# Decay sums of a chunked scan: one product of ones with a gated mask, instead of four products with a spread gate

### What is the reference?

```python
gc = jnp.cumsum(blk(g), axis=-1)            # sums of the log decays within a chunk
diff = gc[..., :, None] - gc[..., None, :]
decay = jnp.where(incl, jnp.exp(jnp.where(incl, diff, 0.0)), 0.0)
A = jnp.where(strict, jnp.einsum('nbhid,nbhjd->nbhij', kb, kc) * decay, 0.0)
Tinv = lax.linalg.triangular_solve(A + eye, ...)          # the chunk's inverse
...
o = (qi * jnp.exp(gi)[..., None]) @ S + att @ v_new
```

### Which lines change?

G is computed differently. Before, for each of 4 heads, the gate column `gg[:, c, d*4+h]`, spread over 128 columns, is the stationary matrix and the triangular mask the moving one: four products of 128 columns. After, GpSimd multiplies the mask by the gates of the four heads into `Ebc[d]` (128x512 float32), and TensorE multiplies a matrix of ones by it, in one product of 512 columns. `Ebc[d]` is later overwritten by the exponential, as before. The gate product of chunk s_ + 1 stands on GpSimd behind P0 of chunk s_, and that of chunk 0 at the start of the scan. ScalarE no longer waits for `kg` of the chunk before; GpSimd's gate product does.

```diff
@@ TensorE, g_decay
-                for h in range(4):
-                    x = pe.matmul(out=ps[:, h * 128:(h + 1) * 128], lhsT=gg[:, c, d * 4 + h:d * 4 + h + 1].to_broadcast([128, 128]),
-                                  rhs=masks[:, d, :], start=True, stop=True)
-                x.then_inc(*pe_gdn.up(("G",) + k))
+                w.wait_ge(*pool_gdn.at(*("mg",) + k))
+                pe.matmul(out=v4(ps), lhsT=masks[:, 0, 127:128].to_broadcast([128, 128]), rhs=Ebc[d], start=True,
+                          stop=True).then_inc(*pe_gdn.up(("G",) + k))
@@ ScalarE, g_decay
-                if s_ >= 1:
-                    w.wait_ge(*pool_gdn.at("kg", l, s_ - 1, d))
@@ GpSimd, end of g_decay, behind P0
+                if s_ < 7:
+                    g_terms(l, s_ + 1, d)
+                yield True
+
+            def g_terms(l, s_, d):
+                c = cd(s_, d)
+                if s_ >= 1:
+                    w.wait_ge(*pool_gdn.at("kg", l, s_ - 1, d))
+                pool.tensor_tensor(out=Ebc[d], in0=m4(masks[:, d, :]), in1=b4(gg[:, c, d * 4:d * 4 + 4]), op=ALU.mult).then_inc(
+                    *pool_gdn.up(("mg", l, s_, d)))
@@ GpSimd, gdn, ahead of the steps (behind the waits for tot and ekl)
+                for d in range(2):
+                    g_terms(l, 0, d)
```

### Where does the old version spend its time?

How to read it: one execution, slowest core, us unless ns; L and a number is a source line. 1 busy time by engine, 2 the same in 40 slices (tenths; PEclk the granted TensorE clock), 3 DMA queues, 4 the chain that set the end, 5 groups by cost and what they waited for, 6 DMA issues and landing times.

```text
span 1796.9 us, 29181 instructions; the slowest of 8 cores (1767.4 to 1796.9 us)
## 1 busy us (share of the span) xinstructions
PE 1456.5 (81%) x10242; PEld 958.1 (53%) x10324; DVE 978.9 (54%) x1599; ACT 715.3 (40%) x1324; POOL 446.2 (25%) x504
## 2 busy tenths in 40 slices
PE   0776789987899997877876768898959999968987
PEld 0543234564788887333343432355549898853433
DVE  0365683337466777223452758814466667742445
ACT  3467684542233332211233778745413332321210
POOL 0133010333535443000001430014243535420000
PEclk9998899998899999888988979999969999979999
DMA  9802744420000002354107031061000000062233
GB/s 218 110 21 34 92 49 66 56 25 13 1 13 14 25 24 42 65 71 71 24 1 127 21 63 24 4 94 24 13 12 1 25 5 21 25 101 34 49 65 117
DMA packets 92414, 83.50 MB, mean 46 GB/s; under 512 B 8048, under 2 KB 85872, under 8 KB 92272
## 3 DMA queue, kind: packets, MB, share of 16 engines
q0 software_dynamic: 65728, 58.04, 23.0%
q1 hardware_dynamic: 26544, 23.59, 4.4%
HBM read 128.90 MB, written 10.75 MB: 78 GB/s over the span
## 4 chain that ended last, share of the span: by engine, by line
PE 60%; DVE 11%; issue 9%; ACT 8%; DMA 8%; POOL 3%; DVEq 0%; ACTq 0%; POOLq 0%
PE pp L691 8%; PE pp L686 8%; PE pp L771 7%; ACT arena L938 4%; PE pp L434 4%; PE pp L766 4%; DMA wr<-w_in 4%; PE pp L516 3%; PE pp L781 3%; PE pp L563 3%; DMA wr<-w_mod 3%; DVE arena L1088 2%; PE ps L536 2%; DVE arena L1096 2%; PE pp L606 2%
## 5 line engine op out<-in xcount | busy, mean ns | idle before, releaser
L938 ACT ACTIVATE arena<-pp 128x1024 bf16<-128x1024 f32 x160 | 157.0, 1022 | 41.3 <-PE ps L536 41.2
L771 PE MATMUL pp<-hT,wr 128*128 128x512 bf16 x602 | 150.9, 392 | 25.1 <-DMA wr<-w_in 24.2
L1088 DVE TENSOR_TENSOR arena<-pp,arena 128x512 f32<-128x512 f32 (+2 forms) x125 | 81.8, 655 | 154.6 <-ACT arena L1069 147.6
L1088 DVE TENSOR_TENSOR wm<-twoI,pp 128x512 f32<-128x512 f32 x112 | 76.7, 685 | 143.1 <-PE pp L686 122.4
L1251 DVE RECIPROCAL scr<-ps 64x512 f32<-64x512 f32 x32 | 107.3, 3355 | 54.1 <-PE ps L536 53.4
L1027 ACT COPY arena<-pp 128x512 f32<-128x512 f32 x80 | 46.8, 585 | 224.0 <-PE pp L691 224.0
L1562 POOL DMA_DIRECT2D wr<-w_in x32 | 28.2, 887 | 393.4 <-PE pp L766 181.2
L516 PE MATMUL pp<-arena 100*128 100x512 bf16 x320 | 100.6, 398 | 29.8 <-ACT arena L938 27.2
L1069 ACT ACTIVATE arena<-pp 128x512 f32<-128x512 f32 x77 | 46.0, 597 | 180.7 <-PE pp L771 175.2
L691 PE MATMUL pp<-arena,wm 128*128 128x128 f32 x768 | 108.8, 285 | 10.7 <-DVE wm L1088 7.7
L771 PEld LDWEIGHTS pp<-hT,wr 128*128 128x128 bf16 x616 | 61.7, 100 | 102.7 <-issue 34.5
(11 more groups left out here) (310 smaller groups left out, 2946.3 us busy)
## 6 DMA issues: line engine op xcount, KB each, us to landing
wr<-w_in POOLq DMA_DIRECT2D x28, 1024.0 KB, 12.9
wm<-w_mod POOLq DMA_DIRECT2D x16, 512.0 KB, 5.5
wr<-w_br POOLq DMA_DIRECT2D x6, 1024.0 KB, 10.4
wr<-w_mod POOLq DMA_DIRECT2D x4, 1024.0 KB, 36.1
x<-xin SPq DMA_DIRECT2D x8, 512.0 KB, 18.4
wr<-w_o POOLq DMA_DIRECT2D x4, 1024.0 KB, 12.6
y<-x SPq DMA_DIRECT2D x8, 512.0 KB, 2.6
nckv<-arena SPq DMA_DIRECT2D x16, 128.0 KB, 1.7
```

The source lines that it names most:

```text
L771: x = pe.matmul(out=gl[:], lhsT=wgp[:, kc, (oc_ % 4) * 128:(oc_ % 4 + 1) * 128], rhs=hT[:, kc, hf * 512:(hf + 1) * 512], start=(kc == 0), ...
L938: act.activation(out=PT[idx % 2], in_=SP2.tile("S", l, idx)[:], func=AF.Exp, scale=SC).then_inc(*act_attn.up(("PT", l, idx)))
L1088: return dve.tensor_tensor(out=out, in0=in0, in1=in1, op=op)
```

### What were the times without the change?

| what | value |
|---|---|
| time, median of 3 runs | 1797.91 us (1797.07 to 1838.54) |
| profiled execution, time and span of its slowest core | 1798.61 us, 1796.9 us |
| busy share of the span: TensorE / VectorE / ScalarE / GpSimd | 81% / 54% / 40% / 25% |
| in the scan of the first layer (435 to 715 us): busy TensorE / VectorE / ScalarE / GpSimd | 245.45 / 187.74 / 87.94 / 125.23 us |
| in the scan of the second layer (1325 to 1595 us): the same | 240.45 / 181.35 / 85.46 / 122.17 us |
| granted clock of TensorE in these two stretches | 0.95 and 0.96 |
| the products of G (L651): instructions, busy | 256, 37.0 us |

### Faster or slower?

The edit cost 0.6% of the run time.

The changed kernel took 1810.3 us, the kernel before 1798.99 us beside it, medians of 14 runs each; the ratio is 1.006 (95% interval 1.0038 to 1.0082), about 11 us slower. The profiled execution took 1810.38 us, and its slowest core's span was 1808.7 us; every core's span was 7 to 17 us longer than in the profile before.

The account below looks back on a forecast made before the run. The prediction took TensorE, nearly full and working in order, to bound the scan. From 1797.9 us it added 5 us of waiting in the fill and subtracted 3 us of gain, giving 1800 us, range 1790 to 1808.

Parts of the forecast that it names:

- that just fits: Steady steps: gates ready near 518.1 and 519.4 us, while TensorE wanted the first at 519.50, so no wait.
- moving kp: Steady steps, GpSimd: kp, moved back by 2.5 us behind the gate products, isn't needed soon.
- The way to slower: Every boundary: late GpSimd gates hold TensorE 2.5 us in 16 steps, 40 us, so 1838 us; over 2% slower: chance 0.03.
- 5 us of waiting: Fill: TensorE waits for gates at the first product and in step 1, some 2.5 us a layer, 5 in all.
- The wait of the second product: Fill, step 1: gates follow the addition ending at 457.57, so the second product starts near 460.1 instead of 459.2 us.
- the 3 us: TensorE, steady steps: the new product gains 0 to 0.2 us a direction, over 28 products perhaps 2 to 3 us.

### Why was the prediction wrong?

The prediction said 1800 us within 1790 to 1808; the kernel took 1810.3 us, 0.6% more than before. That the change stays within 2% was right.

**The main cause.** GpSimd's gate products, one for each direction and step, stand where a step ends, and GpSimd is then still busy where VectorE updates the scan's state with both tensors in SBUF. Beside GpSimd such an operation takes about 1.5 us and not 0.7. In the step from the inverse of chunk 3 to that of chunk 4 (core 0, first layer), two of VectorE's operations that had run mostly alone before now ran beside it: the last of those that carry the state over took 1.52 us and not 0.74, the first multiplication 1.45 and not 0.87. That is 1.36 us, and by just as much TensorE came later to the second product of the inverse (8.75 us behind the transposes, 7.39 before), because VectorE makes the inverse's terms behind these operations. Over the whole kernel VectorE was busy 17 us longer without an instruction more, and TensorE's idle time for those terms rose from 9.5 to 18.0 us over the two layers. Shown by experiment: the same gate products added to the kernel before, unread, made it slower by a ratio of 1.0052 (1.0017 to 1.0087), with 16.6 us of that idle time; moved to a stretch in which VectorE's operations have an operand in PSUM, all gate products stayed, the idle time was 8.0 us and the ratio 1.0022 (0.9997 to 1.0047). This ratio overlaps that of the change, 1.0060 (1.0038 to 1.0082); the idle time and the two steps that had lost most, 32.4 and 33.0 us in place of 34.6 and 35.2 on core 0, tell the two apart.

The Trainium skill, "SBUF — State Buffer", section "Who interferes with whom", says that VectorE instructions with two SBUF inputs contend with GpSimd instructions that read SBUF, over a shared pair of ports that is an exclusive lock. The trace agrees in the durations: 1.45 to 1.64 us beside GpSimd with two SBUF tensors, 0.67 us beside it with one in PSUM.

**Steady steps: "that just fits" was asked of the wrong wait.** The gates were in time: TensorE did not idle ahead of the new product. The step that failed is the one by which moving kp, GpSimd's next product, back by 2.5 us costs nothing, since it isn't needed soon. Its readers were looked at, and not what VectorE does while GpSimd is busy longer. The way to slower that the prediction named had the contention, but with GpSimd late and TensorE held by the gates in 16 steps, 40 us; in fact VectorE was late. Two of the seven steps between the transposes of successive chunks lost 2.1 us each, those in which VectorE also has four operations that carry the state over; in another step, without these four, a stretch of the two multiplications by as much was absorbed (30.8 us before, 30.7 after).

**The 2.1 us.** On core 0, measured from the transposes, the inverse's first product began 3.83 us behind them before and 4.61 after, its second 7.39 and 8.75: 1.36 us are lost by then. Most of the other 0.7 us is TensorE at half clock (granted 0.50, 1.2 GHz and not 2.4) after it had idled 0.92 and 2.11 us; a core that kept its clock after the same idle time needed 0.6 us less for the step. Why one core's clock fell and the other's did not was not tried.

**The fill: 5 us of waiting was mis-sized, and of another kind.** The prediction had TensorE wait for the first gates of a layer and again in the first step. For the first it did not wait: they were finished at 440.8 us, and TensorE came to them at 444.6. In the first step the first product began 0.99 us behind the start of the second transposes and not 0.88, so at most some 0.1 us went to the gates. The wait of the second product rested on its starting at 459.2 us before; by the trace, at a granted clock of 0.50, it started there between 460.2 and 460.4 us, no earlier than the 460.1 at which the prediction had its gates ready. The first step, from the inverse of chunk 0 to that of chunk 1, lost 1.2 us on core 0 of the first layer but 0.2 on core 5. On core 0 both products ran at a granted clock of 0.50, 2.05 and 1.91 us; on core 5 the second took 1.17 us. So the clock, not the gates, made most of the difference between the cores. The kernel before has the same difference: in the second layer this step took 33.8 and 33.9 us on two of its cores and 32.9 on the other six.

**The gain was rightly small, but the 3 us were too much.** The prediction gave at most 0.2 us a direction. The pair takes 1.72 us where it took 1.79, 0.07 us for both directions, so about 1 us over the 14 steady pairs; with the gates made once a layer seven steps took 223.0 us against 223.5 before.

About 2 us of the 11 lie outside the steps compared here and stay open.

### What carries over to other kernels?

Before giving work to GpSimd, look at what VectorE does in that stretch: in this kernel operations with two tensors in SBUF paid for it (1.5 us and not 0.7), those with an operand in PSUM did not (0.67 us), and a late VectorE passed its delay on to whatever stood behind. That the result is ready in time is only half the question. The float32 product over 512 columns cost TensorE nearly the same in one piece as in four (0.86 us and 0.90), so there was little to pay such work with.

### What did the runs show that was not expected?

- GpSimd pays as well: its gate product took 1.04 us by itself and 1.49 us beside VectorE's operations with two SBUF tensors.
- The half clock's extra 0.6 to 0.7 us comes on some cores and not on others in one and the same execution, behind the same idle time of 2.11 us.
